# Layer 0's feed-forward: latent tokens in the first pass, context in the second

**Profile.** The page is one execution under the profiler, slowest core; times in us unless marked ns, Lnnn a source line. Parts: engine busy times, 40 slices in busy tenths (PEclk is TensorE's granted clock), DMA queues, the critical chain, the costliest instruction groups (busy, mean ns, idle before and its releaser), DMA issues. The chain is left out here.

```text
span 3877.9 us, 52395 instructions
## 1 busy us (share of the span) xinstructions
PE 3452.4 (89%) x20514; PEld 2842.9 (73%) x20514; DVE 1605.7 (41%) x2528; ACT 1448.7 (37%) x2360; POOL 1635.6 (42%) x1031
## 2 busy tenths in 40 slices
PE   5998987979779999999998699897887889999996
PEld 4887884656568888887776578785665768888885
DVE  4142546846571222224444135356765812224424
ACT  3421655835351111113331341466754422222221
POOL 2111425923234344446663211236732355556652
PEclk8999987989899999999998899898999989999998
DMA  5333402355423222223332243412254333333332
GB/s 204 113 134 130 122 8 73 75 172 167 144 93 98 66 66 61 65 71 109 115 103 87 103 143 129 146 34 72 67 189 133 109 114 98 98 98 120 113 95 86
DMA packets 194845, 409.49 MB, mean 106 GB/s; under 512 B 15424, under 2 KB 96800, under 8 KB 194624
## 3 DMA queue, kind: packets, MB, share of 16 engines
q1 hardware_dynamic: 172688, 355.31, 29.9%
q10 hardware_dynamic: 19584, 44.65, 3.1%
q0 software_dynamic: 2352, 6.47, 0.6%
HBM read 329.88 MB, written 76.50 MB: 105 GB/s over the span
## 5 line engine op out<-in xcount | busy, mean ns | idle before, releaser
L2580 POOL TENSOR_TENSOR ffn_wlo<-ffn_raw,ffn_whi 128x1024 fp32r<-128x1024 f32 x264 | 641.5, 2437 | 693.4 <-ACT ffn_whi L2492 692.8
L2492 ACT CAST ffn_whi<-ffn_raw 128x1024 fp32r<-128x1024 f32 x264 | 272.9, 1050 | 858.4 <-PE ffn_acc L129 469.5
L2723 DVE TENSOR_TENSOR ffn_silu<-ffn_up,ffn_silu 128x512 f32<-128x512 f32 (+1 forms) x112 | 70.4, 629 | 941.3 <-PE ffn_up L129 941.3
L127 PE MATMUL ffn_acc<-ffn_whi,ffn_hhi 128*128 128x512 f32 x792 | 317.6, 401 | 47.9 <-DVE y L2735 23.9
L127 PE MATMUL ffn_gate<-second_uhi,ffn_whi 128*128 128x512 f32 (+1 forms) x896 | 329.1, 367 | 34.2 <-POOL ffn_wlo L2580 34.2
L2735 DVE TENSOR_TENSOR y<-ffn_acc,y 128x512 f32<-128x512 f32 x360 | 247.9, 690 | 255.5 <-PE ffn_acc L129 255.5
L128 PE MATMUL ffn_gate<-second_ulo,ffn_whi 128*128 128x512 f32 (+1 forms) x896 | 328.4, 366 | 0.0
L129 PE MATMUL ffn_gate<-second_uhi,ffn_wlo 128*128 128x512 f32 (+1 forms) x896 | 328.1, 366 | 0.0
L128 PE MATMUL ffn_up<-second_ulo,ffn_whi 128*128 128x512 f32 (+1 forms) x896 | 326.8, 365 | 0.0
L127 PE MATMUL ffn_up<-second_uhi,ffn_whi 128*128 128x512 f32 (+1 forms) x896 | 326.8, 365 | 0.0
L129 PE MATMUL ffn_up<-second_uhi,ffn_wlo 128*128 128x512 f32 (+1 forms) x896 | 326.5, 364 | 0.0
(11 more groups left out here) (289 smaller groups left out, 8048.9 us busy)
## 6 DMA issues: line engine op xcount, KB each, us to landing
ffn_raw<-w_ffn_dram SPq DMA_DIRECT2D x264, 512.0 KB, 3.5
swa_ada_w<-w_ada_dram SPq DMA_DIRECT2D x20, 2048.0 KB
in_w_raw<-w_in_dram SPq DMA_DIRECT2D x42, 512.0 KB, 3.6
proj_scratch<-in_stage ACTq DMA_DIRECT2D x18, 640.0 KB
gla_kq<-proj_scratch SPq DMA_DIRECT2D x32, 320.0 KB, 11.3
local_qhl<-heads_scratch SPq DMA_DIRECT2D x36, 256.0 KB, 4.5
norm_attention_mix<-mix_scratch SPq DMA_DIRECT2D x18, 512.0 KB, 5.3
h_mid_scratch<-norm_attention_h SPq DMA_DIRECT2D x18, 512.0 KB, 4.8
```

The lines of the kernel that those rows point to most:

```text
L127: pe.matmul(out, st_hi, mv_hi, start=start, stop=False)
L2492: act.copy(whi[:, w % 3, :], raw[:, w % 2, :]).then_inc(w_hi, 1)
L2580: pool.tensor_tensor(wlo[:, w % 3, :], raw[:, w % 2, :], whi[:, w % 3, :].bitcast(F32), ALU.subtract).then_inc(w_ready, 1)
L2723: dve.tensor_tensor(sg[:, n % 2, 0:tn], UP[:, n % 2, 0:tn], sg[:, n % 2, 0:tn], ALU.mult).then_inc(mul_done, 1)
```

**Old kernel.**

| what | value |
|---|---|
| median of 3 runs | 3884.89 us (3875.91 to 3885.75) |
| profiled execution | 3879.71 us, span 3877.9 us |
| busy: PE / DVE / ACT / POOL | 3452.4 / 1605.7 / 1448.7 / 1635.6 us |
| PE, 1200 to 1400 us (layer 0, first pass) | 200.00 us busy, 1063 matmuls |
| PE, 1849 to 1888 us (layer 0, second pass) | 37.55 us busy |
| PE, 2095 to 2150 us (layer 0, after the last group) | 22.20 us busy |
| PE, 3200 to 3400 us (layer 1, matmuls of 512 columns) | 200.00 us busy, 884 matmuls |
| ScalarE, high part of one weight tile | 1050 ns |
| GpSimd, hidden tile of 256 columns, high and low part | 397 and 739 ns |
| GpSimd, low part of a normalised tile | 2890 ns |
| VectorE, high part of a normalised tile | 682 ns |

**Computes.**

```python
def swiglu_sublayer(h, shift, scale, gate, w_g, w_u, w_d, g, b):
    u = modulate(h, shift, scale)
    f = (jax.nn.silu(u @ w_g) * (u @ w_u)) @ w_d
    return post_norm(h, f, gate, g, b)   # layer_norm(ALPHA * h + gate * f)
```

**Change tried.** In layer 0 the first pass takes the 1,024 latent tokens and the second the 256 of the context. The eight tiles of the first pass are normalised in groups 1 to 8 of the second (before, six tiles in groups 1, 2, 4, 5, 7 and 8). Their low parts go from GpSimd to VectorE. The gate row of the other stream is loaded after the last weights. Layer 1 is as before.

```diff
-        passes = [[CHUNKS[0]] if last else [CHUNKS[0], CHUNKS[2]], [CHUNKS[1]]]
+        passes = [[CHUNKS[0]], [CHUNKS[1]]] if last else [[CHUNKS[0], CHUNKS[1]], [CHUNKS[2]]]
...
-        group_of = [1 + 3 * k // 2 for k in range(NT)]
+        group_of = [1 + (3 * k // 2 if last else k) for k in range(NT)]
...
             sp.wait_ge(w_ready, Q * 6)
+            if stream(NT) != stream(NT - 1):
+                sp.wait_ge(gated, NT)
+                sp.dma_start(gate[:, :], t["mod"][layer, 1 - stream(NT):2 - stream(NT), 5 * D:6 * D].to_broadcast([P, D])).then_inc(gate_in, 16)
...
             for q in range(Q):
-                if not last and norm_tile(q - 1) is not None:
-                    low_part(norm_tile(q - 1))
                 if q:
                     split(q - 1, DOWN[1])
...
                 dve.wait_ge(u_done, k + 1)
                 dve.tensor_copy(uhi[:, :, at], x[:, :].rearrange("p (k n) -> p k n", k=KT)).then_inc(u_hi, 1)
+                dve.wait_ge(u_hi, k + 1)
+                dve.tensor_tensor(ulo[:, :, at], x[:, :].rearrange("p (k n) -> p k n", k=KT), uhi[:, :, at].bitcast(F32), ALU.subtract).then_inc(u_lo, 1)
```

**Outcome.** The kernel now needs 2.1% more time.

The changed kernel took 3961.64 us, the median of four runs (3958.13 to 3969.25), against 3881.21 us before in the same comparison (3875.91 to 3885.75): a ratio of 1.021, with a 95% interval of 1.0187 to 1.0233. It is 80.4 us slower. The profiled execution took 3958.13 us, its span is 3956.4 us.

The account below looks back on a forecast made before the run. TensorE set the pace before; in the changed second pass, weight loads, splits and tile work would. 88 us of new loss there, less about 20 us from the tail, made about 68 us slower: 3953 us, range 3910 to 3995.

Parts of the forecast that it names:

- The direction and the mechanism: Layer 0's feed-forward: no matmul work added, second pass held by weights and tiles, tail shorter; about 68 us slower, chance 0.88.
- Matmul pace: TensorE, layer 0's feed-forward: a 256-column matmul every 0.12 us, a 512-column one every 0.226; 17.0 us a second-pass group.
- Groups without a tile: Second pass, three of eleven groups: six weights through two raw buffers take 21 us, 23 with handovers; 6 us lost each.
- Groups with a tile: Second pass, eight of eleven groups: VectorE normalises a tile ahead of its multiply; 27 us a group, 10 us lost each.
- VectorE's part: Second-pass groups with a tile: 12.9 us from gating to multiply, plus high and low parts of 0.7 and about 2 us.
- The way back to the next multiply: Second pass, after the multiply: rest of the down product, a fresh weight split, next gate and up; about 11 us.
- The clock: Second pass: a lower granted clock in TensorE's gaps may cost a little more; no size given.
- The sum of the second pass: Second pass against TensorE's own work: 98 us lost, about 10 of them lost before as well, so 88 new.
- The tail: After the second pass: two tiles left instead of four, at 9.7 us each, gives back about 20 us.
- The low parts: Second pass: the tiles' low parts, now on VectorE ahead of its multiply, take about 2 us.
- The other outcome: VectorE's operations shorten, the weight stream keeps up, groups take 18 us, only the shorter tail counts: 3875 us; faster 0.07.

**Why the prediction was right, and where its sizes were off.**

The main cause of the slowdown: the second pass now has half the matmul work in each group (17.0 us instead of 32.5), but every group still streams and splits the same six weight tiles, which takes 24.5 to 26.6 us even where no tile of 128 tokens is normalised in it. With that tile work left out the kernel still took 3934.3 us against 3961.6 for the change and 3878 before. With a third load buffer and GpSimd's splits cut short as well, it took 3839.8 us and TensorE waited for nothing in the second pass. So, taken out in this order, the tiles cost 27 us and the weight stream 94.5 us; how much of the latter is loads and how much splits stays open, as no run cut the splits alone.

- **The direction and the mechanism** were forecast: no matmul work saved, the second pass bound by weights and tile work instead of TensorE, a shorter tail. The time, 3961.6 us, lies within 3910 to 3995 and 8.6 us above the 3953 named. It came so close in part because two terms missed in opposite directions: the second pass lost 19 us more than forecast, and the tail gave back 5 us more.
- **Matmul pace.** 0.12 us for 256 columns and 0.226 us for 512 gave 17.0 us a group; with nothing in the way a group took 16.98 us.
- **Groups without a tile** were put at 23 us, from a load, a cast and a split passing through two raw buffers. They took 24.5 to 25.4 us, and 26.6 with all tiles left out. This term was mis-sized. The trace shows a longer ring: two of the three split buffers come free only when a down product ends, and GpSimd then makes five low parts of 2.4 us and a hidden tile before the next one can start (17.5 us, of which 4.5 are waits for casts and loads), and that product takes 8.6 us more. Waits for loads are only part of it: a third raw buffer alone took 28 us off.
- **Groups with a tile** were put at 27 us and took 30.2. VectorE's part was right in total (12.9 + 0.7 + 2 forecast, 16.2 measured). The way back to the next multiply was put at about 11 us and took 14.0: ScalarE, in order, casts weights behind its normalise, where it waits 2.6 us for the down product and 2.5 us for a load, then modulates (2.9 us) and reloads its table (1.28 us) before the activation that the next multiply needs.
- **The clock** was called a small extra and stood in the sum at nothing. It was not small. The granted clock fell to 0.85 over the second pass, from 0.98, and in the ring the down product took 8.6 us where the full pace gives 5.4. TensorE was busy 221.3 us there, 8.3 of them with transposes of tiles; the same matmuls took 174.7 us in the kernel without tiles, with a third load buffer and short splits, at a clock of 1.00. So by estimate about 38 us of the pass's loss went to the slower clock, and 75 us to waits; both lie inside the group times above.
- **The sum of the second pass**: 98 us of loss were forecast, 10 of them there before. Against the kernel that waits for nothing, whose last multiply starts at 2081.09 us, the loss is 121.9 us (2203.00), and before it was 14.6 us (2095.73). So +107 instead of +88.
- **The tail**, from the last multiply to the next projection, was to give back 20 us and gave 25.0: two tiles less at 9.7 us each, and the four of before had 2.9 us of waiting and one slow operation of 3.25 us in addition.
- **The low parts** of the tiles on VectorE, counted at 2 us, took 3.35. Moving them back to GpSimd gave 3967.4 us, which can't be told from the change.
- **The other outcome** that was named, groups of 18 us and only the shorter tail left, did not come: even with a third raw buffer and seven tiles cut to 32 features on VectorE and ScalarE, those groups took 22.4 us in the mean and the kernel 3897.3 us.

**What to carry to other kernels.**

When weights are streamed once per pass, the cost of a group has a part that goes with its tokens and a part that does not; a split into uneven passes starves the small one, so divide the fixed part (loads, casts, splits, handovers through the buffers) by the smallest pass's matmul time first. Trace the ring: which event frees a buffer, which queue then works in order, and what the next product needs; its length sets the group, not the sum of one engine's busy time (GpSimd was busy 17.3 of 25.4 us in a group without a tile). Delays in one ring may hide each other: here VectorE's tile work cut to 32 features gave 18 us, the tiles left out 27 and a third load buffer 28, but the tiles left out, the buffer and short splits together gave 122 (no run shows the short splits alone). So take them away together before calling one small. And count the slower clock that follows a stall, not the stall alone.

**What the runs showed of the hardware.**

VectorE and GpSimd took turns. A low part on VectorE took 3.35 us in all eight groups while GpSimd split weights, where VectorE operations of the same size take 1.23 to 1.28 us in the tail. In the kernel with a third load buffer, and nothing else changed, the same low part took 1.30 us in all eight groups; there each began 0.6 us after GpSimd's split had ended. In the kernel with seven tiles cut to 32 features and a third raw buffer, VectorE's timeline has:

```profile
2050.61 0.18 DVE L2700 TENSOR_TENSOR y<-y,ffn_mod_gate 128x32 f32<-128x32 f32 x1
...
2052.16 1.72 DVE L2715 SCALAR_TENSOR_TENSOR y<-y,ffn_mv,ffn_lng 128x32 f32<-128x32 f32 x1
```

The second, no larger, began during a GpSimd split and took nearly ten times as long, so cutting its data did not cut its time. In the changed kernel GpSimd's timeline has, beside VectorE's low part of 1937.21 us:

```profile
1937.13 2.34 POOL L2583 TENSOR_TENSOR ffn_wlo<-ffn_raw,ffn_whi 128x1024 fp32r<-128x1024 f32 x1 [3.07 <-ACT ffn_whi L2495]
1939.41 1.40 POOL L2589 CAST ffn_hhi<-ffn_silu 128x256 fp32r<-128x256 f32 x1
```

The cast, 0.40 us elsewhere, took 1.40 here, while VectorE ended its low part at 1940.56. The Trainium skill, "SBUF — State Buffer", section "Who interferes with whom", says that a VectorE instruction with two SBUF inputs contends with a GpSimd instruction that reads SBUF; the 3.35 us agree: the low part that began at 1937.21 us outlasted the split that GpSimd ran until 1939.4 by 1.15 us, about its time alone.

After a wait of 3.8 us TensorE's matmuls of 512 columns started 0.43 us apart (2184.27 to 2184.70 us in the trace of the change), at a granted clock of 0.50:

```profile
2183.68:2188.90 5.22, 5.22 (x12) 4.14 (x13) 0.69 (x1) 1.04 (x1) 3.45 (x3) 0.50 0.43 124
```

This is the lower of its two levels, 1.2 GHz; at the end of the same down product they were 0.23 us apart, the level of 2.4 GHz. The Trainium skill, "TensorE: Matmul & The Clock Gate", section "Part 1: The HAM clock gate", tells of these two levels, and the spacing and the granted clock agree. So this stall cost its own length and then a slower start: the 24 matmuls took 8.6 us instead of 5.4. In the kernel where no group stalled, the granted clock stayed at 1.00 over the second pass.
